# FFN gate and up products: high part of the weights for all eight slices first, then the low part

### Which function is being tuned?

```python
def swiglu(h, w_gate, w_up, w_down):                       # layers 0 and 1
    return (jax.nn.silu(h @ w_gate) * (h @ w_up)) @ w_down

def conv_ffn(x, g, w_up, dw_w, dw_b, w_down):              # layer 2
    h = causal_depthwise_conv(rms_norm_2(x, g) @ w_up, dw_w, dw_b)
    gate, up = h[..., :D_FF_2], h[..., D_FF_2:]
    return (jax.nn.silu(gate) * up) @ w_down
```

### What does the change do?

In `up`, the loop over the slices is made twice for each half: first all products with `wh`, then all with `wl`. The wait for `lo_done` moves from the top of the step to the place between the two loops of half 0; at the top stands a wait for `hi_done`. The products are the same ones, in another order. The first steps and the down products are as before.

```diff
                 def up(j, jj):
                     n, m = n0 + j, m0 + j
                     ns, s = (n0 + jj) % 3, (m0 + jj) % 3
-                    pe.wait_ge(lo_done, n + 1)
+
+                    pe.wait_ge(hi_done, n + 1)
 
                     pe.wait_ge(prod_done, m + 1)
                     for half in range(2):
                         b = bank[4 + 2 * (jj % 2) + half]
+                        o = bank[4 + s][:, half * SEQ:(half + 1) * SEQ]
                         for k in range(KD):
                             a = (2 * k + half) * P
                             if layer < 2:
                                 pe.matmul(b[:, :].rearrange("p (a s) -> p a s", a=2), wh[ns][:, a:a + P],
                                           xhl[:, :, k, :], start=k == 0, stop=False, skip_group_check=True)
+                                continue
+                            for x_ in (xh, xl):
+                                pe.matmul(o, wh[ns][:, a:a + P], x_[:, k, :], start=k == 0 and x_ is xh, stop=False)
+                        if half == 0:
+                            pe.wait_ge(lo_done, n + 1)
+                        for k in range(KD):
+                            a = (2 * k + half) * P
+                            if layer < 2:
                                 ins = pe.matmul(b[:, 0:SEQ], wl[ns][:, a:a + P], xh[:, k, :], start=False,
                                                 stop=k == KD - 1, skip_group_check=True)
                                 continue
-                            ins = three(bank[4 + s][:, half * SEQ:(half + 1) * SEQ], wh[ns][:, a:a + P],
-                                        wl[ns][:, a:a + P], xh[:, k, :], xl[:, k, :], k == 0, k == KD - 1)
+                            ins = pe.matmul(o, wl[ns][:, a:a + P], xh[:, k, :], start=False, stop=k == KD - 1)
                         if layer < 2 and half == 0:
                             ins.then_inc(gate_done, 1)
                     ins.then_inc(block_used, 1)
```

### What did one profiled run look like?

How to read it: one execution, slowest core, us unless ns; L and a number is a source line. 1 busy time by engine, 2 the same in 40 slices (tenths; PEclk the granted TensorE clock), 3 DMA queues, 4 the chain that set the end, 5 groups by cost and what they waited for, 6 DMA issues and landing times.

```text
span 928.1 us, 15275 instructions
## 1 busy us (share of the span) xinstructions
PE 893.5 (96%) x5692; PEld 805.6 (87%) x5692; DVE 630.7 (68%) x962; ACT 472.2 (51%) x741; POOL 124.6 (13%) x96
## 2 busy tenths in 40 slices
PE   4999999999999999999999999999999799999996
PEld 4888888888998788888888899998998799999995
DVE  3897677766556588776677686986644776665655
ACT  5854444434546465444444634555544665555543
POOL 2200000000000000000000500001100255544541
PEclk9999999999999999999999999999999989999999
DMA  9767666643332388666546665411553575666611
GB/s 306 216 195 229 187 184 202 199 141 118 126 130 94 98 230 250 205 198 183 181 140 213 153 184 177 131 47 69 181 179 94 182 225 170 195 195 177 179 40 46
DMA packets 189284, 154.27 MB, mean 166 GB/s; under 512 B 6401, under 2 KB 174557, under 8 KB 189229
## 3 DMA queue, kind: packets, MB, share of 16 engines
q1 hardware_dynamic: 187629, 149.19, 53.4%
q0 software_dynamic: 752, 2.39, 1.0%
q10 hardware_dynamic: 848, 1.92, 0.6%
HBM read 151.92 MB, written 1.05 MB: 165 GB/s over the span
## 4 chain that ended last, share of the span: by engine, by line
PE 83%; DVE 6%; ACT 4%; DMA 2%; issue 2%; POOL 2%; SPq 0%; POOLq 0%; ACTq 0%; DVEq 0%
PE bank L1751 17%; PE bank L1753 16%; PE bank L1752 16%; PE bank L1880 16%; PE bank L1882 8%; DVE wl L1037 2%; ACT wh L577 2%; DMA raw<-in_pool_w 1%; PE bank L1844 1%; PE bank L2199 1%; ACT junk L586 1%; PE bank L1768 1%; PE bank L2222 1%; POOL st L1663 1%; DMA raw<-in_xattn_wv 1%
## 5 line engine op out<-in xcount | busy, mean ns | idle before, releaser
L1880 PE MATMUL bank<-xhl,wh 128*128 128x512 f32 x672 | 235.3, 394 | 0.6 <-DVE wl L1037 0.6
L1882 PE MATMUL bank<-xhl,wl 128*128 128x256 f32 x672 | 186.4, 277 | 0.0
L1751 PE MATMUL bank<-xhl,wh 128*128 128x256 f32 (+1 forms) x520 | 149.2, 287 | 3.5 <-DVE wl L1037 2.8
L1880 PEld LDWEIGHTS bank<-xhl,wh 128*128 128x128 f32 x672 | 126.0, 188 | 30.0 <-DVE wl L1037 0.8
L1752 PE MATMUL bank<-xhl,wh 128*128 128x256 f32 (+1 forms) x520 | 148.1, 285 | 0.0
L1753 PE MATMUL bank<-xhl,wl 128*128 128x256 f32 (+1 forms) x520 | 148.1, 285 | 0.0
L1037 DVE TENSOR_TENSOR wl<-raw,wh 128x2048 fp32r<-128x2048 f32 (+5 forms) x55 | 111.8, 2039 | 44.3 <-ACT wh L577 44.1
L646 ACT ACTIVATE wh<-raw 128x2048 fp32r<-128x2048 f32 x57 | 109.1, 1915 | 51.2 <-PE bank L1882 48.0
L1882 PEld LDWEIGHTS bank<-xhl,wl 128*128 128x128 f32 x672 | 126.2, 188 | 1.8
L577 ACT ACTIVATE wh<-raw 128x2048 fp32r<-128x2048 f32 (+5 forms) x55 | 94.2, 1719 | 33.4 <-PE bank L1753 10.8
L1751 PEld LDWEIGHTS bank<-xhl,wh 128*128 128x128 f32 (+1 forms) x520 | 100.1, 193 | 4.9 <-DVE wl L1037 3.0
(11 more groups left out here) (309 smaller groups left out, 1661.3 us busy)
## 6 DMA issues: line engine op xcount, KB each, us to landing
raw<-in_ffn_w_up SPq DMA_DIRECT2D x88, 512.0 KB, 6.0
draw<-in_ffn_w_down SPq DMA_DIRECT2D x66, 512.0 KB, 3.5
raw<-in_ffn_w_gate SPq DMA_DIRECT2D x44, 512.0 KB, 5.1
raw<-in_w_in SPq DMA_DIRECT2D x18, 512.0 KB, 5.0
raw<-in_mla_w_o SPq DMA_DIRECT2D x8, 512.0 KB, 4.2
raw<-in_xattn_wv SPq DMA_DIRECT2D x8, 512.0 KB, 5.4
raw<-in_w_out SPq DMA_DIRECT2D x8, 512.0 KB, 4.3
raw<-in_xattn_wq SPq DMA_DIRECT2D x8, 512.0 KB, 4.6
```

What stands on the lines that cost most here:

```text
L1751: pe.matmul(outp, a_hi, b_hi, start=start, stop=False, **kw)
L1880: pe.matmul(b[:, :].rearrange("p (a s) -> p a s", a=2), wh[ns][:, a:a + P], xhl[:, :, k, :], start=k == 0, stop=False, skip_group_check=True)
L1882: ins = pe.matmul(b[:, 0:SEQ], wl[ns][:, a:a + P], xh[:, k, :], start=False, stop=k == KD - 1, skip_group_check=True)
```

### How fast was the old version?

| | |
|---|---|
| median of 3 runs | 928.3 us (928.22 to 930.02) |
| the profiled execution, its own time | 929.87 us |
| its span in the trace | 928.1 us |
| TensorE products busy (PE) | 893.5 us, 96% of the span |
| VectorE busy (DVE) | 630.7 us, 68% |
| ScalarE busy (ACT) | 472.2 us, 51% |
| GpSimd busy (POOL) | 124.6 us, 13% |
| mean granted TensorE clock | 0.995 |
| chain that ended last, share of PE | 83% |

### What was predicted before the run?

The prediction took TensorE to bound the FFNs, running almost without a gap. From 928.3 us it took 4.6 for layer 2's third step and 0.6 for layer 1, and added 1.0: 924.1 us, range 921.8 to 927.6.

### Did it help?

New time over old: 0.997, so close to no change.

The kernel with the change took 927.33 us (median of 11 runs, 925.18 to 929.84), the kernel before, measured with it, 929.9 us (11 runs, 928.22 to 932.35). The ratio is 0.997 with a 95% interval of 0.9957 to 0.9984, or 2.8 us less (1.5 to 4.0). The profiled execution took 925.18 us, its span is 923.4 us, 4.7 us less than the span of before, and its mean granted clock 0.998 against 0.995. The two profiled executions thus lie further apart than the runs do.

The account below looks back on a forecast made before the run.

Parts of the forecast that it names:

- Where TensorE waits: At the gate and up products of two steps: 0.6 us in layer 1, 2.79 us in layer 2's third step.
- the earlier start: Layer 2's third step starts at 740.24 us, on the high part, with 0.4 us idle ahead and 0.4 us inside.
- the case of a fallen clock: If the clock falls all the same, the earlier start alone gives back 2.4 us; time near 926.3 us.
- The lost pace is worth 2.7 us: Layer 2's third step ran 8.45 us, clock 0.64 after the wait; at 0.12 us a product it needs 5.8 us.
- The expectation that the clock stays up behind the two short stops: Layer 2's third step: two short gaps replace one long one, so the clock stays full, as behind the 0.6 us gap.
- The order, at 1 us against: Allowance of 1 us, a judgement, for the other order of 512 and 256 columns and 63 more waits inside steps.
- The feared loss of 0.19 us in each of the 63 steps: Strongest way to slower: the wait inside steps stops loading weights ahead; 12 us more, about 935 us; slower 0.07.

Follow-up runs that it names:

- second comparison: The full change with no further edit, run again against the kernel before: 926.23 us against 929.97, ratio 0.9957.

### Why was the prediction right in its mechanism and too large in one term?

**The cause.** In layer 2's third step TensorE stood idle for 2.8 us, until the low part of a late block of weights was there. With the change it starts on the high part: idle time of 0.46 and 0.16 us is left, and the step ends 4.7 us earlier in the two profiled traces (746.40 against 751.07). The new order and later wait in this step alone, 62 others untouched, gave 0.9958 of the time before; in layers 0 and 1 alone they gave 1.0004. The new order alone, with the wait for the low part left at the top of every step, gave 1.0018. Converting that block earlier, with no new order at all, gave 0.9954. So the late block is what the change works around, and the order is only its means.

**Where TensorE waits, and the earlier start: right.** Two waits were named, 0.6 us in layer 1 and 2.79 us in layer 2; both went. The part of the gain at the step that is not the clock's, the earlier start, was forecast at 1.9 us: 4.6 less 2.7. With the clock up, wait and step took 2.80 + 5.86 = 8.66 us in the old form and 0.46 + 6.26 = 6.72 us with the change: 1.9 us. The 2.4 us named for the case of a fallen clock left out the stop of 0.4 us that the new order has inside the step.

**"The lost pace is worth 2.7 us": the step that failed.** The profiled execution of before ran the step in 8.45 us instead of 5.8, with a granted clock of 0.64 between 745 and 750 us, and the prediction took the 2.7 us of difference off in full, as if every execution paid them. Not every one does. Behind the same wait of 2.8 us the step took 8.45 us in that execution, 7.20 us in a kernel with only the order changed, and 5.86 us, with no loss at all, in a kernel with only layers 0 and 1 changed. The term is a mean over executions. That the wait is what lowers this mean is shown: the three kernels that kept the idle 2.8 us (the one before, the new order alone, the change in layers 0 and 1 alone) had mean clocks of 0.9951 and 0.9952, the four without it 0.9969 to 0.9974. By the mean clocks, 0.9952 over 52 executions of before and 0.9969 over 17 with the change, the term is an estimated 0.0017 x 927 = 1.6 us. This is rather too much, as half clock also counts while TensorE is idle: from 740 to 750 us of the trace of before the same working gives 5 x 0.33 + 5 x 0.36 = 3.4 us, and the step lost 2.7. TensorE kept busy with unused products during the wait, which takes away the loss of pace and leaves the wait, moved the time by 1.2 us (2.7 less to 0.3 more). The expectation that the clock stays up behind the two short stops came out at this step in each of the three traces that have them, 6.26 us each time.

**The order, at 1 us against: right in size.** It was a judgement for the order and 63 more waits, with no measured number behind it, so that it came out is in part luck. In layers 0 and 1, from the first to the last of the 88 down products, the kernels with the old order took 165.2 to 165.3 and 165.3 to 165.8 us, those with the new one 165.7 to 165.8 and 165.9 to 166.3 us; the middles differ by 0.5 and 0.55 us, about 1 us in all. It is the order that costs, and not the wait: a step of these layers takes 5.55 us in the old order and 5.58 in the new one, and 5.58 as well where the new order has no wait inside the step. By the runs the order alone cost 1.7 us (0.3 to 3.1), and the change in layers 0 and 1 alone, with the 0.6 us wait gone, 0.3 us (0.8 less to 1.5 more). In layer 2, where all products have 256 columns, the distance is 169.2 to 169.3 us in every kernel. The feared loss of 0.19 us in each of the 63 steps, from weights that could not be loaded ahead across the wait, did not appear. Why runs of equal products are a little slower than alternating ones in layers 0 and 1 was not tried.

**The sum anew.** 1.9 for the wait, 0.6 for layer 1 and 1 back for the order make 1.5 us less. The executions with a mean clock of 0.998 or more show about that: 927.1 us before, 925.6 us with the change. They are seven of each, and the change in the one step alone gave 925.9, 1.2 us less where 1.9 were due, so the close agreement is in part luck. An estimated 1.6 us of clock on top makes 3.1 us; measured were 2.8 us (1.5 to 4.0) and, in a second comparison, 4.0 us (ratio 0.9957, 0.994 to 0.9974), against 4.2 forecast. The second interval holds 4.2, so the runs alone would not show that the term was too large; the traces and the mean clocks do. The forecast of the time itself, 924.1 us against 927.33, missed by 3.2 us, and half of that is its starting value: 928.3 us was the median of three runs, and 11 runs of the same kernel gave 929.9, 1.6 us more.

**What stays open.** Where the clock falls in the executions without a trace isn't known. Apart from the last few microseconds of each, three of the eight traces have their half clock away from this step: behind the normalisation ahead of layer 2 in two, and near 612 us in one. Two have it at the step, and three have none. How often the fall of before was at this step could not be counted.

### What carries over to other kernels?

When a trace shows a wait and a lower clock behind it, price them apart: the idle time is paid in each execution, the lost pace only in some, so take that term from the mean clock of many runs or from several traces. When an engine waits for a conversion in one step of many, look first at where that conversion is issued; moving it earlier gave here as much as reordering the products of every step. A reordering that helps in one place should be made in that place, since it may cost a little in all the others.

### What did the runs show of the hardware?

- A wait of TensorE of 2.8 us, ahead of the same step, was followed by a slower step in two traced executions (8.45 and 7.20 us) and by none in a third (5.86 us).
- In two traces, that of the kernel with unused products during the wait and that of the second run of the change, the clock was down behind the normalisation ahead of layer 2, where TensorE stood still for 1.27 and 0.77 us with 1.06 us of small products between (0.81 and 0.76 granted from 725 to 730 us). The same two stops stand in the other six traces without a fall behind them, so that they are the cause is not shown.
- Products of 256 columns start 0.12 us apart at the full level, 2.4 GHz, and 0.21 us apart at the half one, 1.2 GHz; no pace between held for longer. The Trainium skill (TensorE: Matmul & The Clock Gate, "What's actually happening") names two states of the array's clock, a half and a full rate, and says that how busy TensorE has been recently sets it. The traces agree on the two levels; as to what sets it, the same 2.8 us of idle time was followed by the half level in two traces and not in a third.
- Eight products of 512 columns and then eight of 256 take 0.230 + 0.119 = 0.349 us a pair (103.38 to 105.22 to 106.17 us in the trace of the change), alternating ones 0.346 us (16 pairs in 5.54 us in the trace of before). The whole steps show the same: 5.58 against 5.55 us.
